# Moving twelve group projections from the first block of a hybrid encoder layer into the second

## The edit

The first block keeps all eight chunks for groups 0 and 1, the four key chunks for group 2 and the meta tokens: 20 full sums instead of 32, and the same four small ones. The other twelve (the key chunks of group 3, the other four chunks of groups 2 and 3) become the first twelve units of the second block, which then has 108 units instead of 96, of eight pieces each. The steps can take eight pieces throughout, and the constant in the estimate of a step grows from 500 to 900. In the first block the sums, weight loads and copies are placed by tables, the first weight chunk is loaded ahead of the third tile, the gain and the shift have semaphores of their own, and ScalarE scales a tile ahead of the high part of the one before. The head weights of the last group (`wi`) aren't there when the second block starts, so they are loaded and transposed behind its fifth unit.

```diff
 def unit_order():
-    many = len(OTHERS)
-    units = [(c, g, k) for k, c in enumerate(OTHERS[:many - 2]) for g in (2, 3)]
-    units += [(OTHERS[k], g, k) for g in (2, 3) for k in (many - 2, many - 1)]
-    return units + [(c, g, len(OTHERS) + k) for k, c in enumerate(OTHERS) for g in (0, 1)], 2 * OTHERS
+    many, left = len(OTHERS), len(LEFT)
+    units = [(c, 3, k) for k, c in enumerate(LEFT[:KEY_CHUNKS])]
+    units += [(c, g, KEY_CHUNKS + k) for k, c in enumerate(LEFT[KEY_CHUNKS:]) for g in (2, 3)]
+    units += [(c, g, left + k) for k, c in enumerate(OTHERS[:many - 2]) for g in (2, 3)]
+    units += [(OTHERS[k], g, left + k) for g in (2, 3) for k in (many - 2, many - 1)]
+    half = len(units)
+    return units + [(c, g, left + many + k) for k, c in enumerate(OTHERS) for g in (0, 1)], LEFT + 2 * OTHERS, half
...
-        return 500 + 1.2 * index + tally + chosen
+        return 900 + 1.2 * index + tally + chosen
...
-        steps[n] = range(done, done + min(many, KT if done < many_in_all // 2 or n > LAST_STEP - HEADS else KT - 1))
+        steps[n] = range(done, done + min(many, KT))
...
+LEFT = [10, 5, 15, 4, 11, 12, 13, 14]
...
-            SUMS = [(g, c) for g in range(NG) for c in range(NF)] + [(NG, c) for c in range(KEY_CHUNKS)]
+            SUMS = [(g, c) for g in range(2) for c in range(NF)] + [(2, c) for c in range(KEY_CHUNKS)] + [(NG, c) for c in range(KEY_CHUNKS)]
+            BEHIND = {3: [0], 4: [1], 5: [2], 6: [3], 7: [4], 8: [5], 9: [6, 7, 8], 10: [9], 11: [10], 12: [11],
+                      13: [12, 13, 14, 15, 16], 14: [17], 15: [18], 16: [19, 20, 21, 22, 23]}
...
             def sums_behind(i):
-                return [2 * (i - TPG), 2 * (i - TPG) + 1] if TPG <= i < TILES else []
+                return BEHIND.get(i, [])
...
                     load(1)
-                    sp.dma_start(shift[:, :], ln0_b.rearrange("(a d) -> a d", a=1).to_broadcast([P, D])).then_inc(gb_loaded, 16)
+                    sp.dma_start(shift[:, :], ln0_b.rearrange("(a d) -> a d", a=1).to_broadcast([P, D])).then_inc(shift_loaded, 16)
+                    load_held(0)
...
-                    sp.dma_start(wi_all, proj[R_WI:R_WI + HEADS, PAD + META:LP]).then_inc(wi_loaded, 16)
+                    sp.dma_start(wi_all[:, 0:EARLY], proj[R_WI:R_WI + HEADS, PAD + META:PAD + META + EARLY]).then_inc(wi_loaded, 16)
...
+                            if u + 1 == 12:
+                                for v in range(3):
+                                    sp.wait_ge(stored[v], 16)
...
+                            if u == LATE_WI - 1:
+                                load_late_wi()
...
+                    def turn_late_wi():
+                        pe.wait_ge(wi_loaded, 64)
+                        for t in range(EARLY // P, TILES):
+                            at = 2 * P + (t - EARLY // P) * HEADS
+                            pe.transpose(back[:, at:at + HEADS], wi_all[:, t * P:t * P + P], ident[0:HEADS, 0:HEADS])
```

More of the change, by code:

```diff
@@ L140, in columns @@
         chosen = [1, 2, 1, 2, 1, 1, 1, 0][h] * width(t + 1) if 0 < t < 2 * LATE - 1 else 0
-        return 500 + 1.2 * index + tally + chosen
+        return 900 + 1.2 * index + tally + chosen
     steps, lead, passed, total = {}, KT * (-FIRST_STEP - IDX_AHEAD), 0, sum(columns(n) for n in range(-IDX_AHEAD, LAST_STEP + 1))
-    done, many_in_all, held_at = 0, KT * len(UNITS), LAST_STEP
+    done, many_in_all, first_half, held_at = 0, KT * len(UNITS), KT * FIRST_HALF, LAST_STEP
     for n in range(FIRST_STEP, LAST_STEP + 1):
@@ L151, in piece_steps @@
         many = max(0, min(int(due + 0.01), many_in_all) - done)
-        if done < many_in_all // 2:
-            many = min(many, many_in_all // 2 - done)
-            held_at = n if done + many == many_in_all // 2 else held_at
+        if done < first_half:
+            many = min(many, first_half - done)
+            held_at = n if done + many == first_half else held_at
         elif n <= held_at + RELOAD_STEPS:
             many = 0
-        steps[n] = range(done, done + min(many, KT if done < many_in_all // 2 or n > LAST_STEP - HEADS else KT - 1))
+        steps[n] = range(done, done + min(many, KT))
         done = steps[n].stop
+    assert done == many_in_all
     return steps
 OTHERS = [0, 1, 2, 3, 6, 7, 8, 9] + list(range(SPLIT_CHUNKS, 2 * SPLIT_CHUNKS))
-UNITS, LOADS = unit_order()
+LEFT = [10, 5, 15, 4, 11, 12, 13, 14]
+UNITS, LOADS, FIRST_HALF = unit_order()
+LEFT_UNITS, LATE_WI, EARLY = KEY_CHUNKS + 2 * (len(LEFT) - KEY_CHUNKS), 5, 3 * GROUP
 LAST_OF_LOAD = {k: max(u for u, x in enumerate(UNITS) if x[2] == k) for k in range(len(LOADS))}
@@ L225, in project_and_select @@
             acc = [a.ps(f"acc{v}", [P, GROUP]) for v in range(4)]
-            gb_loaded, zero_ready, zero_stored = a.sem("gb_loaded"), a.sem("zero_ready"), a.sem("zero_stored")
+            gain_loaded, shift_loaded = a.sem("gain_loaded"), a.sem("shift_loaded")
+            zero_ready, zero_stored = a.sem("zero_ready"), a.sem("zero_stored")
             x_loaded, w_loaded = a.sems("x_loaded"), a.sems("w_loaded", len(FIRST_CHUNKS))
@@ L238, in project_and_select @@
             NT, NF = len(TOKENS), len(FIRST_CHUNKS)
-            SUMS = [(g, c) for g in range(NG) for c in range(NF)] + [(NG, c) for c in range(KEY_CHUNKS)]
+            SUMS = [(g, c) for g in range(2) for c in range(NF)] + [(2, c) for c in range(KEY_CHUNKS)] + [(NG, c) for c in range(KEY_CHUNKS)]
+            BEHIND = {3: [0], 4: [1], 5: [2], 6: [3], 7: [4], 8: [5], 9: [6, 7, 8], 10: [9], 11: [10], 12: [11],
+                      13: [12, 13, 14, 15, 16], 14: [17], 15: [18], 16: [19, 20, 21, 22, 23]}
+            HELD = {4: [0], 5: [1], 6: [2], 7: [3], 8: [4], 9: [5], 10: [6, 7]}
+            COPIED_AHEAD = {12: [11, 12, 13]}
+            COPIED_BEHIND = BEHIND | {12: [], 13: [14, 15, 16]}
             def ready_at(g):
@@ L249, in sums_behind, with held_ahead @@
             def sums_behind(i):
-                return [2 * (i - TPG), 2 * (i - TPG) + 1] if TPG <= i < TILES else []
+                return BEHIND.get(i, [])
             def held_in(i):
-                return [2 * (i - 3), 2 * (i - 3) + 1] if 3 <= i < 3 + NF // 2 else []
+                return HELD.get(i, [])
+            def held_ahead(i):
+                return [c for n in ((9, 10) if i == 2 * TPG else (i + 1,)) for c in held_in(n)] if i <= 2 * TPG else []
             def width_of(g):
@@ L276, in store, with load_held @@
                         sp.dma_start(h0[col:col + n, :], hb[i % 3][0:n, :]).then_inc(h_stored[i % 3], 16)
+                    def load_held(c):
+                        sp.dma_start(raws[c], columns(FIRST_CHUNKS[c])).then_inc(w_loaded[c], 16)
                     def store_sum(k):
@@ L289, in _ @@
                     load(0)
-                    sp.dma_start(gain[:, :], ln0_g.rearrange("(a d) -> a d", a=1).to_broadcast([P, D])).then_inc(gb_loaded, 16)
+                    sp.dma_start(gain[:, :], ln0_g.rearrange("(a d) -> a d", a=1).to_broadcast([P, D])).then_inc(gain_loaded, 16)
                     load(1)
-                    sp.dma_start(shift[:, :], ln0_b.rearrange("(a d) -> a d", a=1).to_broadcast([P, D])).then_inc(gb_loaded, 16)
+                    sp.dma_start(shift[:, :], ln0_b.rearrange("(a d) -> a d", a=1).to_broadcast([P, D])).then_inc(shift_loaded, 16)
+                    load_held(0)
                     sp.wait_ge(zero_ready, 1)
@@ L300, in _ @@
                             load(i + 2)
-                        for c in held_in(i + 2):
-                            sp.dma_start(raws[c], columns(FIRST_CHUNKS[c])).then_inc(w_loaded[c], 16)
-                        if i == 7:
+                        if 0 < i < NF:
+                            load_held(i)
+                        if i == 8:
                             for u in range(2):
@@ L307, in _ @@
                         store(i)
[L308 to L311, removed]
+                        for _ in COPIED_AHEAD.get(i - 1, []) + COPIED_BEHIND.get(i - 1, []):
+                            store_sum(done)
+                            done += 1
                         if i == 6:
@@ L344, in _ @@
                         if i == 1:
-                            pool.wait_ge(gb_loaded, 32)
+                            pool.wait_ge(shift_loaded, 16)
                         if i:
@@ L371, in statistics @@
                         if i == 0:
-                            dve.wait_ge(gb_loaded, 32)
+                            dve.wait_ge(gain_loaded, 16)
                         dve.scalar_tensor_tensor(out=hb[v][0:n, :], in0=xt[u][0:n, :], scalar=mean_var[u][0:n, 0:1], in1=gain[0:n, :],
@@ L448, in copy_sum @@
                         act.activation(part[k % 3][:, 0:n], acc[k % 4][:, 0:n], ACT.Copy).then_inc(acc_copied, 1)
-                    done = 0
+                    scale(0)
                     for i in range(NT):
-                        scale(i)
-                        for c in held_in(i):
+                        if i + 1 < NT:
```

(29 more changed lines are left out.)

## The program it belongs to

```python
h = layer_norm(concat([meta_tokens, x]), ln0_g, ln0_b)
proj = h @ w_in
qa, ka, va, qb, cb, qi, ki, wi, gates = split(proj)
c_kv = rms_norm(cb, kv_norm_g)
k_idx = layer_norm(ki, k_idx_g, k_idx_b)
rel = relu(einsum('bqhd,bsd->bqhs', qi, k_idx))      # 8 index heads
score = einsum('bqh,bqhs->bqs', wi * scale, rel)     # then the 256 largest visible keys
...                                                  # two attentions, gates, output, SwiGLU
```

## Where the time went without the edit

| | before |
|---|---|
| time, median of 3 (lowest to highest) | 3760.42 us (3756.92 to 3764.18) |
| span of the profiled execution | 3757.7 us |
| TensorE (PE) busy | 3489.3 us, 93% |
| VectorE (DVE) busy | 2203.1 us, 59% |
| ScalarE (ACT) busy | 1915.6 us, 51% |
| GpSimd (POOL) busy | 1686.2 us, 45% |
| mean granted TensorE clock | 0.966 of full speed |

### Profiler output for the unedited kernel

One profiled execution on the slowest core, in us unless ns is written; L12 is line 12 of the kernel. 1 busy time (PEld: TensorE's weight loads), 2 busy tenths in 40 slices (PEclk: granted clock), 3 DMA queues, 4 the chain that ended last, 5 costly groups with the idle time before them and its releaser, 6 DMA issues. The chain is left out here.

```text
span 3757.7 us, 52376 instructions
## 1 busy us (share of the span) xinstructions
PE 3489.3 (93%) x17866; PEld 2916.1 (78%) x17866; DVE 2203.1 (59%) x3093; ACT 1915.6 (51%) x3583; POOL 1686.2 (45%) x1778
## 2 busy tenths in 40 slices
PE   6998899888989999999997998999999999999997
PEld 5876677666768888988996876778887888888786
DVE  4206788787532465667542665775556555555867
ACT  3213687788634698888554332343334333344443
POOL 6212343665311222222002665656665666554756
PEclk9988999999977999999998999999999999999998
DMA  7323333322321111100004455654445444375663
GB/s 252 148 68 105 104 93 116 122 74 81 92 76 37 44 42 33 40 21 17 18 16 149 141 178 196 236 194 147 169 154 174 167 144 149 110 257 188 235 224 132
DMA packets 328392, 464.22 MB, mean 124 GB/s; under 512 B 22856, under 2 KB 216600, under 8 KB 324408
## 3 DMA queue, kind: packets, MB, share of 16 engines
q1 hardware_dynamic: 300000, 383.28, 31.4%
q10 hardware_dynamic: 28128, 77.60, 5.6%
HBM read 307.02 MB, written 153.78 MB: 123 GB/s over the span
## 5 line engine op out<-in xcount | busy, mean ns | idle before, releaser
L2525 POOL TENSOR_TENSOR ff_rounded_ring<-ff_raw,ff_rounded_ring 128x512 fp32r<-128x512 f32 x264 | 382.1, 1459 | 292.3 <-ACT ff_rounded_ring L2672 289.5
L100 PE MATMUL ff_bank<-ff_rounded_pair,ff_rounded_ring 128*128 128x512 f32 x1232 | 483.1, 392 | 16.4 <-POOL ff_rounded_ring L2525 10.7
L101 PE MATMUL ff_bank<-ff_rounded_pair,ff_rounded_ring 128*128 128x512 f32 x1232 | 481.4, 391 | 0.0
L102 PE MATMUL ff_bank<-ff_rounded_pair,ff_rounded_ring 128*128 128x512 f32 x1232 | 481.3, 391 | 0.0
L1695 PE MATMUL at_ctx<-at_p_t,at_c_nat 128*128 128x128 f32 (+1 forms) x2432 | 351.2, 285 | 7.9 <-ACT at_ctx_t L1808 7.0
L1695 PEld LDWEIGHTS at_ctx<-at_p_t,at_c_nat 128*128 128x128 f32 (+1 forms) x2432 | 306.1, 194 | 37.6 <-ACT at_ctx_t L1808 13.0
L1802 ACT ACTIVATE at_p_t<-at_turn 128x512 f32<-128x512 f32 (+4 forms) x416 | 213.0, 544 | 206.9 <-PE at_turn L1672 173.1
L2530 POOL TENSOR_TENSOR ff_rounded_ring<-ff_raw,ff_rounded_ring 128x512 fp32r<-128x512 f32 x154 | 212.0, 1382 | 177.1 <-ACT ff_rounded_ring L2722 177.1
L2953 DVE TENSOR_TENSOR ff_rounded_a_ring<-ff_f_q,ff_rounded_a_ring 128x512 fp32r<-128x512 f32 x154 | 211.7, 1386 | 131.7 <-ACT ff_rounded_a_ring L2714 130.6
L100 PEld LDWEIGHTS ff_bank<-ff_rounded_pair,ff_rounded_ring 128*128 128x128 f32 x1232 | 232.6, 189 | 69.2 <-POOL ff_rounded_ring L2525 14.3
L102 PEld LDWEIGHTS ff_bank<-ff_rounded_pair,ff_rounded_ring 128*128 128x128 f32 x1232 | 232.6, 189 | 48.6
(11 more groups left out here) (382 smaller groups left out, 9049.8 us busy)
## 6 DMA issues: line engine op xcount, KB each, us to landing
f_kept<-ff_resid SPq DMA_DIRECT2D x154, 256.0 KB, 2.6
ff_f_q<-f_kept ACTq DMA_DIRECT2D x12, 2816.0 KB, 10.9
pj_raw<-in_w_in SPq DMA_DIRECT2D x50, 512.0 KB, 4.5
proj<-se_row SPq DMA_DIRECT2D x96, 256.0 KB, 2.4
ff_raw<-in_w_ff_gate SPq DMA_DIRECT2D x22, 1024.0 KB, 10.9
ff_raw<-in_w_ff_up SPq DMA_DIRECT2D x22, 1024.0 KB, 6.2
ff_raw<-down_comb SPq DMA_DIRECT2D x88, 256.0 KB, 2.7
ff_raw<-in_w_ff_down SPq DMA_DIRECT2D x66, 256.0 KB, 3.1
```

The costliest lines, as they stand in the source:

```text
L100: pe.matmul(out, lhs_lo, rhs_hi, start=start, stop=False, skip_group_check=goes_on)
L101: pe.matmul(out, lhs_hi, rhs_hi, start=False, stop=False, skip_group_check=goes_on)
L102: return pe.matmul(out, lhs_hi, rhs_lo, start=False, stop=stop, skip_group_check=goes_on)
L2525: pool.tensor_tensor(ring[:, step % RING, 1, :].rearrange("p (k c) -> p k c", c=P), f_operand(it, q, m), f32(ring[:, step % RING, 0, :]).r ...
```

## Timing with the edit

The edit cost 0.86% of the run time.

The change made the kernel slower: 3791.66 us (median of 4, 3790.77 to 3798.25) against 3762.3 us (median of 4, 3756.92 to 3767.97), a recorded ratio of 1.0086 with an interval of 1.0071 to 1.0100 (the two medians alone give 1.0078). The profiled execution spans 3788.9 us, 31.2 us more than the one of before.

What follows compares the result with a forecast made beforehand. TensorE was taken to set the first block's pace, with ScalarE and VectorE holding some second-block steps. The terms -65 (first block), +27 (moved work returning) and +12 (second block's start) gave -26 us: 3734 us, range 3710 to 3766.

Steps and rivals of the forecast that it cites:

- the first block, forecast at -65 us: First block: TensorE sets the pace, so twelve fewer full sums at 5.44 us each end it about 65 us earlier.
- sums begin one tile sooner: First block: the sums that stay start one tile earlier; unpriced, taken as cancelling against the tile chain showing.
- the tile chain may show: First block: less TensorE work behind each tile may expose the tile chain; unpriced, taken as cancelling the sooner start.
- The start of the second block: First four units use one weight tile each; GpSimd's low halves expose three waits of about 4 us: +12 us.
- The index steps: Second block: of 65 us of moved matmuls, 38 us are absorbed, so 27 us come back.
- gaps take up part of the moved work: Second block: work put into TensorE's idle pieces, where ScalarE and VectorE hold the step, is free; 38 us absorbed.
- The hope that the clock gains from a fuller engine: Second block, 320 to 500 us: the clock of 0.83 may gain a little from a fuller engine; no time given.
- The strongest way to the slower side: Second block: idle pieces can't be filled, all 65 us return, start costs 12 to 18 us: about 3775 us; slower 0.15.

## Review

### Why the prediction was wrong

The main cause: the new order in the first block, which splits each weight chunk only after the sum before it has been copied out and puts one sum instead of two behind a tile. With the old order put back in the first block, and still the same twelve sums moved out of it, the block took 195.1 us instead of 232.6 and the kernel 3757.27 us against 3757.79 us before (ratio 1.0001, 0.9991 to 1.0010, where the change alone had 1.0086).

- **Where the prediction failed: the first block, forecast at -65 us, measured at -18.3 us (250.9 to 232.6 us).** The forecast took twelve sums at their 5.44 us each, which presumes that TensorE stays the engine that sets the pace, and set "sums begin one tile sooner" against "the tile chain may show" as cancelling, without a price for either. They don't cancel. The 5.44 us were read behind the last tile, where nothing but sums is left to do. Among the tiles, sums did begin sooner (the first eviction at 42.1 us instead of 59.6), but TensorE then stood 4.2 us in each of five tiles for GpSimd's low half of a weight chunk, and behind each gap its matmuls started 0.43 us apart instead of 0.23, so a tile with one sum took 13.3 us where a tile with two had taken 11.8. With the gaps filled by matmuls whose result is overwritten, the tiles took 10.9 us and the kernel 3777.46 us, about 14 us less: 2.4 us of each tile had been the lower clock. With the weights split two tiles earlier the waits for them vanished, the block took 210.3 us and the kernel 3771.72 us; waits for normalized tiles then took part of their place (51.2 us instead of 38.6). The changed kernel's code had all of this: the copy of a sum stands ahead of the next split in ScalarE's order.
- The Trainium skill ("TensorE: Matmul & The Clock Gate", section "HAM oscillation — how this bites in real kernels") describes a loop that waits for a DMA between short bursts of matmuls, so that each burst begins at the lower clock. This case's trace agrees, with the wait on GpSimd instead of a DMA: the granted clock was 0.74 from 49 to 106 us, and 1.00 there once the waits were filled with matmuls.
- **The twelve sums themselves were worth 55.8 us and not 65, even in the old order.** Of the missing 9.5 us, 5.8 us are idle time of TensorE, whose waits for normalized tiles grew from 36.2 to 41.2 us, so the tile chain did show; the other 3.7 us are busy time that didn't leave (61.6 us less instead of 65).
- **The start of the second block (up to its first index scores), forecast at +12 us, measured at +23.2 us (42.1 to 65.3 us).** The mechanism was right: weight tiles that serve one unit expose three waits for GpSimd's low half, queued behind the key normalization, of 15.0 us together instead of 12. What was left out is 3.0 us more of a wait for a DMA (7.5 us instead of 4.5), and the clock, 0.74 instead of 0.86 in this stage, with which TensorE was busy for 5.2 us longer. With the low halves moved ahead of the normalization in GpSimd's order the stage took 44.4 us and the kernel 3770.6 us.
- The Trainium skill ("Perfetto Trace Analysis", section "Tensor Engine Instruction (MATMUL, LD_WEIGHTS)") says that ScalarE, VectorE and GpSimd take their instructions strictly first in, first out. The trace agrees: a low half whose input was ready at 258.64 us began at 272.72 us, with GpSimd idle for 10.5 us of it ahead of an instruction that stood first.
- **The index steps (from there to the attention), forecast at +27 us, measured at +30.7 us** (27.7 us with both repairs). That gaps take up part of the moved work was right, but less of it than forecast: PE's idle time there fell by 27.8 us (102.0 to 74.3), not by 38, and its busy time grew by 58.5 us, not by 65. Why busy time grew by less than 5.44 us a moved unit isn't shown. Nor is the share of the larger constant in the estimate of a step and of the eight pieces per step, which came with the change and weren't varied. The hope that the clock gains from a fuller engine wasn't met: 0.96 before and after.
- **The strongest way to the slower side** (all 65 us come back in the index steps, 3775 us) isn't what happened; the loss came from the stage where the whole gain was to arise.

With both repairs, the old order in the first block and the low halves ahead of the key normalization, the kernel took 3729.72 us, 28.5 us less than the kernel before; the forecast was 26 us less. That these two agree is partly luck. The first block then gave 55.9 us and not 65, the start cost 2.3 us and not 12, and the index steps cost 27.7 us against 27: two misses of 9 to 10 us cancel. The later stages, which nothing touched, came out 5.2 us shorter on top. The forecast's direction holds for the move of the work, and not for the change that carried it out.

What stays open is how the 37.5 us of the first block's order divide. Splitting the weights earlier gave 22.3 us of them. For the other 15.2 us there is a candidate that wasn't tested by itself: the high half of tile 8 has to wait for the eighth sum of the first group, whose buffer it takes, and with one sum behind a tile ScalarE stood idle there for 21.0 us, and for 20.8 us with the earlier split, but nowhere longer than 8.8 us behind the first sum with the old order.

### What to carry to other kernels

Work taken off a busy engine is worth its duration only if the engine stays busy; read in the changed code what each remaining piece will wait for, instruction by instruction in every engine's order. Where a copy of one result stands ahead of the preparation of the next operand on the same engine, the two form a loop; prepare operands several pieces ahead. A short wait on TensorE that recurs is to be priced with the matmuls behind it at the lower clock (here 2.4 us a tile on top of 4.2 us), and a queue that waits for something late ahead of something ready is repaired by swapping the two.

### What the runs showed of the hardware

- Matmuls whose result is thrown away made the kernel faster: 90 of them in five gaps of 4.2 us took the granted clock from 0.74 to 1.00 (49 to 106 us) and 15.9 us off the first block.
- A wait can cost more than its length: three waits of 15.0 us, taken away, shortened their stage by 20.9 us, 6.6 us of them as busy time of the same matmuls, with the granted clock at 0.85 instead of 0.74.
